# Latent projection of a hybrid attention trunk: high and low weights side by side in one matmul

## The edit

The high and the low latent weights become two halves of one tile. The high part of the tokens is loaded once and multiplied by both halves, 384 columns wide, into 384 columns of the bank; the low part of the tokens is multiplied by the high weights alone and added onto the first 192. The two halves are added on the way out of PSUM by one VectorE reduction, which takes the place of ScalarE's copy. The step `lat` of the common list is now VectorE's and no longer ScalarE's; everything else, the order of the list among it, is as before.

```diff
-        lat_hi = sb("lat_hi", [P, KT, LAT_COLS], F32R)
-        lat_lo = sb("lat_lo", [P, KT, LAT_COLS], F32R)
+        lat_both = sb("lat_both", [P, 2, KT, LAT_COLS], F32R)
+        lat_hi, lat_lo = lat_both[:, 0], lat_both[:, 1]
...
-            return ps[0:n, 5 if second_bank(j) else 6, 0:P + DH]
+            return ps[0:n, 5 if second_bank(j) else 6, 0:2 * (P + DH)].rearrange("p (t c) -> p t c", t=2)
...
+                both = latent_bank(j)
                 for d in range(KT):
-                    still = h_hi[:, d, c0:c0 + n], h_lo[:, d, c0:c0 + n]
-                    for i, (w, h) in enumerate(three_pass(lat_hi[:, d, 0:P + DH], lat_lo[:, d, 0:P + DH], *still)):
-                        ins = nc.tensor.matmul(latent_bank(j), h, w, start=d == 0 and i == 0, stop=d == KT - 1 and i == 2)
+                    still_hi, still_lo = h_hi[:, d, c0:c0 + n], h_lo[:, d, c0:c0 + n]
+                    nc.tensor.matmul(both, still_hi, lat_both[:, :, d, 0:P + DH], start=d == 0, stop=d == KT - 1, skip_group_check=True)
+                    ins = nc.tensor.matmul(both[:, 0], still_lo, lat_hi[:, d, 0:P + DH], start=False, stop=d == KT - 1, skip_group_check=True)
                 ins.then_inc(lat_done, 1)
...
-            def take_latent(j):
-                act.wait_ge(lat_done, j + 1)
-                if j >= 4:
-
-                    act.wait_ge(latT_done, pair_of[j - 4] + 1)
-                n = key_tile(lat_tiles[j])[1]
-                nc.scalar.activation(latr[0:n, j % 4, :], latent_bank(j), ACT.Copy).then_inc(raw_done, 1)
...
+            def add_latent_parts(j):
+                dve.wait_ge(lat_done, j + 1)
+                if j >= 4:
+
+                    dve.wait_ge(latT_done, pair_of[j - 4] + 1)
+                both = latent_bank(j)
+                nc.vector.tensor_reduce(latr[0:both.shape[0], j % 4, :], both.rearrange("p t c -> p c t"), AX_X, ALU.add).then_inc(raw_done, 1)
```

More of the change, by code:

```diff
@@ L687, in _ @@
                     high_part(i)
-                elif what == "lat":
-                    take_latent(i)
                 elif what == "lsq":
@@ L791, in _ @@
                     low_part(i)
+                elif what == "lat":
+                    add_latent_parts(i)
                 elif what == "lsq":
```

## What the kernel has to compute

```python
h = rmsnorm(x, g_norm)
proj = jnp.einsum('btd,de->bte', h, w_in)
(q_a, ckv, q_i, k_i, w_i, g_a, q_b, k_b, v_b, g_b, q_c, k_c, v_c, g_c) = jnp.split(proj, _SPLIT_AT, axis=-1)
ckv = rmsnorm(ckv, kv_norm_g)            # (2064, 128): every core needs all keys
y_a = dsa_mixer(q_a, ckv, q_i, k_i, w_i, w_uk, w_uv, pos, k_sel)   # k_i: (2064, 64)
...
return x + jnp.einsum('bte,ed->btd', y, w_out)
```

## The kernel as it stood

| | |
|---|---|
| median of three runs | 676.66 us (675.57 to 689.85) |
| span of the profiled execution, slowest core | 675.2 us |
| span of the eight cores | 665.5 to 675.2 us |
| TensorE busy | 618.0 us (92%) |
| VectorE busy | 424.8 us (63%) |
| ScalarE busy | 342.3 us (51%) |
| TensorE busy in 79.8 to 120, 120 to 144, 144 to 198 us | 40.20 of 40.20, 24.00 of 24.00, 50.02 of 54.00 |
| VectorE and ScalarE busy in 144 to 198 us | 35.50 and 36.08 of 54.00 |
| granted TensorE clock, mean of this core | 0.984 |

### One profiled run, no edit

How to read it: one execution, slowest core, us unless ns; L and a number is a source line. 1 busy time by engine, 2 the same in 40 slices (tenths; PEclk the granted TensorE clock), 3 DMA queues, 4 the chain that set the end, 5 groups by cost and what they waited for, 6 DMA issues and landing times. The chain is left out here.

```text
span 675.2 us, 11607 instructions; the slowest of 8 cores (665.5 to 675.2 us)
## 1 busy us (share of the span) xinstructions
PE 618.0 (92%) x4427; PEld 552.7 (82%) x4427; DVE 424.8 (63%) x711; ACT 342.3 (51%) x658; POOL 108.2 (16%) x94
## 2 busy tenths in 40 slices
PE   2968999989989999999999999999989989998885
PEld 1858999989888899998788888787767978887764
DVE  4662665546845746799999966767684544443344
ACT  4452664645855644144454124565667457656142
POOL 0222131110002110112004252120032520000000
PEclk9999899998999999999999999999999999999998
DMA  8979878533435161223203869699701200000171
GB/s 226 264 213 239 230 217 249 174 85 120 142 102 152 56 169 56 81 98 107 77 1 96 187 173 194 155 245 285 180 2 32 95 32 2 1 2 1 52 261 63
DMA packets 80839, 86.31 MB, mean 128 GB/s; under 512 B 9120, under 2 KB 70112, under 8 KB 79632
## 3 DMA queue, kind: packets, MB, share of 16 engines
q1 hardware_dynamic: 78368, 78.65, 42.6%
q0 software_dynamic: 2416, 6.91, 3.2%
HBM read 61.99 MB, written 18.30 MB: 119 GB/s over the span
## 5 line engine op out<-in xcount | busy, mean ns | idle before, releaser
L134 PE MATMUL ps<-h_hi,key_weights 128*128 128x416 f32 (+1 forms) x320 | 86.1, 350 | 2.4 <-PEq L288 1.9
L1100 PE MATMUL ps<-key_weights,h_hi 128*128 128x512 f32 (+1 forms) x272 | 85.3, 395 | 0.2 <-DVE m_stage L1328 0.2
L521 PE MATMUL ps<-h_hi 128*128 128x256 f32 (+1 forms) x240 | 71.9, 300 | 9.0 <-DVE p_stage L748 6.7
L521 PE MATMUL ps<-h_lo,h_hi 128*128 128x256 f32 (+1 forms) x240 | 69.9, 291 | 0.0
L521 PE MATMUL ps<-h_hi,h_lo 128*128 128x256 f32 (+1 forms) x240 | 69.5, 289 | 0.0
L134 PEld LDWEIGHTS ps<-h_hi,key_weights 128*128 128x128 f32 x320 | 58.7, 188 | 3.1 <-issue 2.9
L1100 PEld LDWEIGHTS ps<-key_weights,h_hi 128*128 128x128 f32 (+1 forms) x272 | 49.4, 183 | 13.8 <-issue 0.7
L1735 DVE TENSOR_TENSOR_SCAN m_rem<-m_rem,key_raw 128x1024 f32<-128x1024 f32 x16 | 37.1, 2319 | 30.9 <-ACT m_rem L1685 30.9
L1281 DVE TENSOR_SCALAR_CACHE_REDUCE plain_ki<-plain_first_keys,m_small 128x2064 f16<-128x2064 f32 x24 | 56.5, 2355 | 0.0
L134 PE MATMUL ps<-h_lo,key_weights 128*128 128x416 f32 (+1 forms) x160 | 55.9, 349 | 0.0
L521 PEld LDWEIGHTS ps<-h_hi 128*128 128x128 f32 x240 | 47.3, 197 | 10.0 <-issue 7.2
(11 more groups left out here) (267 smaller groups left out, 1395.6 us busy)
## 6 DMA issues: line engine op xcount, KB each, us to landing
p_xt<-in_x SPq DMA_DIRECT2D x16, 512.0 KB, 7.6
plain_h_hi<-in_w_own SPq DMA_DIRECT2D x15, 512.0 KB, 6.5
plain_h_lo<-in_w_own SPq DMA_DIRECT2D x15, 512.0 KB, 7.9
s_k_c<-m_stage SPq DMA_DIRECT2D x32, 208.0 KB, 2.2
h_hi<-s_k_c SPq DMA_DIRECT2D x8, 516.0 KB, 15.1
key_raw<-in_w_key SPq DMA_DIRECT2D x8, 512.0 KB, 4.0
plain_h_lo<-in_w_out SPq DMA_DIRECT2D x8, 512.0 KB, 10.5
plain_h_lo<-plain_h_lo SPq DMA_DIRECT2D x16, 224.0 KB, 2.8
```

Of the source, the lines that this page charges most:

```text
L134: ins = nc.tensor.matmul(bank[:, 0:c1 - c0], w, h, start=k == 0 and j == 0, stop=k == KT - 1 and j == 2, skip_group_check=True)
L521: ins = nc.tensor.matmul(out, w, h, start=k == 0 and j == 0, stop=k == KT - 1 and j == 2)
L1100: ins = nc.tensor.matmul(out, h, w, start=k == 0 and j == 0, stop=k == KT - 1 and j == 2, skip_group_check=True)
```

## A guess before measuring

TensorE was taken as the bound around the change, but not all the way, with another loop pacing the middle tiles. -1.8 + 2 + 2.8 - 2.2 gave about +1 us: 677.5 us, 672.5 to 684 in 8 of 10 cases.

## Measured

The kernel now needs 0.88% more time.

The kernel with the change takes 681.4 us (median of four; 681.32 to 682.51) against 676.12 us before (median of four; 673.61 to 689.85): ratio 1.0088, 95% interval 1.0061 to 1.0115. It is 5 us slower, where about 1 us was forecast; both lie within the 2% that the forecast called no change.

The account below looks back on a forecast made before the run.

Parts of the forecast that it names:

- TensorE's saving: Latent products: three matmuls per 128 input features become two, 0.37 us less per key tile, 6.2 us for seventeen, only partly arriving.
- the fifth batch: Batch with one latent bank: its second tile's wait for an eviction grows about 3 us, 1 won back: +2 us.
- the tail: Six latent tiles after the last transposes keep TensorE's saving: -2.2 us.
- The price of a wide matmul: Latent matmuls on TensorE: 0.175 us estimated for 384 columns; two matmuls 0.285 us in place of three at 0.33.
- The tiles before the turns: Five latent tiles before 144 us, where TensorE is busy throughout: -1.8 us.
- The turns: Loop of ScalarE, VectorE and transposes, 8.43 us each: latent squares wait for reductions behind normalising, about 1.4 us more per turn.
- Two full turns: Number of turns of that loop counted as lengthened, about 1.4 us each: +2.8 us.
- The rival that every turn would fall to half speed: Longer TensorE idle in each turn halves its speed, about 4 us per turn, near 692 us; slower by over 2%: 0.04.

## Afterwards

### Why the prediction was right or wrong

**The direction and the kind of cause were right.** The prediction said that TensorE's saving would be eaten by the eviction of the latents from PSUM, because VectorE does it only after normalising two token tiles. That is the main cause of the measured slowdown. From the first latent product to the next stage the kernel before needs 121.4 us and the changed one 126.1, which is 4.7 us of the 5.3 that the whole kernel lost. With the wide matmuls kept and the eviction left to ScalarE (which copied one half only) this stretch takes 117.9 us and the kernel 673.2; with the old 192-column matmuls and only the eviction moved to VectorE it takes 128.4 us and the kernel 682.7 (one time each). So the matmuls give 3.5 us, and the eviction takes 7.0 to 8.2. The time lay inside the stated range, but the sum was 4 us too low, with the fifth batch undersized and the tail followed along the wrong path.

**The price of a wide matmul was right.** One of 384 columns and one of 192 were taken as 0.285 us together, from rows of 400 and 192 columns; the trace has 0.29. By the Trainium skill, TensorE: Matmul & The Clock Gate, Back-to-back issue gap, an isolated matmul at full clock follows the last after its columns over 2.4 GHz plus 2.5 ns. An estimate by that is 0.163 and 0.083 us, 0.245 together. The traces have more: 0.29 for the pair, and 0.11 for 192 columns with a weight load each.

**The tiles before the turns:** -1.8 us was forecast from five tiles at 0.37. The time from the first latent product to the start of batch 6's normalising, the last ahead of the turns, shrank from 71.8 to 70.7 us, so 1.1 arrived. The first of the five is the tile of the 16 meta tokens and gained next to nothing: 2.14 us before and 2.10 after, on the profiled core. The other four gained 0.37 each, as forecast; some 0.4 us went to the products between them, and why stays open.

**The fifth batch was undersized.** Its two latent tiles share one PSUM bank, so the second waits until the first is evicted. That it would wait some 3 us longer was right: 2.10 us before, 5.66 after. But I counted +2 us where the step between the normalisings of batches 6 and 7, in which this wait falls, grew from 12.0 us (mean of eight cores) to 15.6, +3.6. The missing part is the clock. Behind the wait of 2.10 us three cores kept full speed (a step of 10.5 us, the first matmul 0.33 us) and five dropped to half (12.1 to 13.4 us; on the profiled one the first matmul took 0.50); behind 5.66 us all eight dropped, with 0.66 us for the first wide one. The prediction read the profiled core, which had paid for the lower clock already, as if every core had: on that core the step grew by 2.3 us, from 13.39 to 15.72. With a second bank for that batch the wait was gone and the stretch 6.1 us shorter, and the kernel was level with the one before (0.9985, interval 0.9946 to 1.0025).

**The turns were a little oversized, and their cause is only in part the one named.** A turn runs from one start of normalising to the next. +1.4 us each was forecast and 1.11 measured, 8.43 to 9.54; the prediction's own times, 175.87 and 177.5 us, give 1.6. I gave it all to ScalarE's squares, which wait for the reductions. With ScalarE evicting, and on VectorE reductions of the same size that nothing waits for, the turn was 9.09 us. So 0.66 us comes by another way: ScalarE's root of the latents' mean square waited 0.74 us for a small VectorE step behind the reductions, and the second token eviction stands behind that root. The other 0.45 us goes with the squares' own wait; the split is not exact, as ScalarE still made its two latent copies there.

**The tail is the step that failed.** -2.2 us was forecast for six tiles behind the last transposes of tokens, as if only TensorE counted there. From the last normalising to the next stage the time went from 20.85 to 20.74 us, -0.1. Two things were wrong. Only four latent tiles stand behind those transposes, from 185.22 us on in the kernel before; the other two run inside the turns. With the wide matmuls and ScalarE's eviction the tail is 19.31 us, so TensorE's saving there was 1.5 us, four tiles at 0.37. And the moved eviction took 1.4 of it back. ScalarE's squares wait for reductions behind the last normalising just as in a turn (1.93 us), its last token evictions and the scaling of the latents follow later, and TensorE stands idle 0.67 us for the scaled latents and 0.31 us for a bank. "Two full turns" should have been two and a good part of a third.

**The sum:** forecast -1.8 + 2 + 2.8 - 2.2 = about +1; measured -1.1 + 3.6 + 2.2 - 0.1 = +4.6 (4.7 by the whole stretch). The rest of the time moved too, and by more than the 0.6 us that is left: by the mean of the eight cores in the one profile of each kernel, the part before the stretch was 1.6 us shorter and the part behind it 2.1 us longer (471.5 to 473.6). On the profiled core the granted clock from 198 to 206 us fell from 1.00 to 0.94 and from 206 to 260 us from 1.00 to 0.98. Whether the change causes either was not tried. The rival that every turn would fall to half speed did not come: the transposes of one batch ran at the lower clock on four of the eight cores, and on two of them a turn grew by it, to 9.64 and 9.70 us.

### What to carry to other kernels

When an operation moves to another engine, price the place in that engine's order, not only its duration. A reduction of 0.55 us behind 2.5 us of other work, with a single buffer waiting for it, made one step 3.6 us longer, and every turn 1.1. The Trainium skill, PSUM — Partial Sum Buffer, Engine vs sequencer instructions, calls the queues of ScalarE and VectorE strict first-in, first-out, and the waits above agree, such as the 5.66 us. Look also for the small steps that now stand behind the moved one: where nobody waited for the reductions, the wait for one such step of 0.15 us still made a turn 0.66 us longer. Before a faster TensorE form is adopted, look for the loops that it isn't part of (here a turn of 8.43 us between ScalarE, VectorE and the transposes), and count them in the tail as well. With VectorE's eviction a second buffer at the seam between two phases was worth 6.1 us, more than the 3.5 of the form itself. And a term read from one core's trace is that core's: here the others ran at another clock.

### What the runs showed that was not expected

The lower clock did not come on every core behind the same wait: behind 2.10 us of idle three of eight cores kept full speed and five did not, behind 5.66 us none did. That made the step between two batches scatter from 10.5 to 13.4 us before, and fixed it at 15.3 to 15.7 after. With ScalarE's eviction and a second bank, nothing waits there and all eight cores agree within 0.2 us (115.2 to 115.4), where the kernel before spread over 3.0.

A single compare in the choice of the bank was worth nearly as much as the matmul form: with ScalarE's eviction 2.7 us of the stretch against 3.5. The kernel that has both runs at 0.9908 of the time before, though it leaves the product with the low weights out of its result. The earlier second bank in the kernel before, with its narrow matmuls, was not run.
